# Moving two groups of a modulation product from behind a context block to beside its attention heads

### Which function is being tuned?

```python
def second_block(x, c, ctx, c_ctx, w_mod, b_mod, w_in, ...):
    sc, sc_ctx = jax.nn.silu(c), jax.nn.silu(c_ctx)
    h_ctx = ctx
    for l in range(DEPTH):                                 # DEPTH = 2
        # the modulation: per layer one row of 6 * 1024 for x, one for the context
        sh1, s1, g1, sh2, s2, g2 = jnp.split((sc @ w_mod[l] + b_mod[l])[:, None, :], 6, axis=-1)
        csh1, cs1, cg1, csh2, cs2, cg2 = jnp.split(sc_ctx @ w_mod[l] + b_mod[l], 6, axis=-1)
        hc = modulate(h_ctx, csh1, cs1)
        ...                                                # attention of x and of the context
        x = x + g2 * peer(modulate(x, sh2, s2), peer_wq[l], peer_keys[l], peer_u[l], peer_v[l])
        if not last:
            oc_attn = attend_context(qc, kc, vc)           # 8 heads, 2 tiles of 128 queries
            oc_conv = conformer_conv(uc, ...)              # 31 taps
            h_ctx = h_ctx + cg1 * merge_groups(oc_attn, oc_conv, ...)
            h_ctx = h_ctx + cg2 * peer(modulate(h_ctx, csh2, cs2), ...)
    return rms(x) * final_g

def reference(x, ...):
    return second_block(first_block(x, ...), c_2, ctx_2, ...)
```

### What was edited?

Two of the groups that ran behind the block (6 and 7) change places with later ones in the order: groups 3 to 6 now run beside the heads, after heads 1, 3, 6 and 9, group 7 runs between the two tiles of expert scores, and groups 8 to 11 run behind the block. The homes, the order of the loads, the block's own late weight chunks (4 to 7) and the bias rows follow; the first block's raw taps and its chunks 0 to 3 are asked for in another place among the last groups, and the bias tables of the first block (`bias_pe`) are computed after group 9 instead of group 8.

```diff
--- before.py
+++ after.py
@@ -113,9 +113,9 @@
 
 
 MODS_N, MODP, MODW = 6, 4, D // 4
-MOD_SETUP, MOD_BESIDE = 2, 6
+MOD_SETUP, MOD_BESIDE = 2, 8
 FRONT, SECOND, LOWER, UPPER, TAIL = range(5)
-MOD_HOME = [FRONT, SECOND, SECOND, UPPER, LOWER, LOWER, TAIL, LOWER, UPPER, TAIL, LOWER, UPPER]
+MOD_HOME = [FRONT, SECOND, SECOND, LOWER, UPPER, LOWER, UPPER, LOWER, TAIL, LOWER, UPPER, TAIL]
 
 PAIRED_ROWS = [(0, 4, TOPK), (4, TOPK, 4)]
 PAIRED = sum((a1 - a0) * nb for a0, a1, nb in PAIRED_ROWS)
@@ -571,8 +571,8 @@
         CAT_ORDER = [("O", 0), ("Y", 0), ("Y", 1), ("O", 1)]
 
         CONV_STEP = 12
-        MOD_STEPS = (4, 10)
-        MOD_BETWEEN = 3
+        MOD_STEPS = (1, 3, 6, 9)
+        MOD_BETWEEN = 5
 
         def stream_pe_cols(pe, s, banks, groups, stage):
 
@@ -1688,7 +1688,7 @@
             NB = 3 * P
             HANK = [AR[:, 6 * D + h * NB:6 * D + (h + 1) * NB] for h in range(5)] + [BC["PROJ2"][:, D:D + NB]]
             of_setup = Groups()
-            BIAS_BEHIND = 8
+            BIAS_BEHIND = 9
 
             def setup_pe(pe, banks):
                 s, groups = layers[0], of_setup
@@ -1826,63 +1826,63 @@
 
                 def beside(late_chunk, gates):
                     sp.wait_ge(s.groups_done, groups.of("proj", 1, 1))
+                    mod_load(sp, 3)
+                    sp.wait_ge(s.groups_done, groups.of("u", 7))
                     mod_load(sp, 4)
-                    sp.wait_ge(s.groups_done, groups.of("u", 7))
-                    mod_load(sp, 3)
                     sp.wait_ge(s.groups_done, groups.of("mod", 2))
                     mod_bias(sp, 3)
                     sp.wait_ge(s.groups_done, groups.of("mod", 3))
                     mod_bias(sp, 4)
+                    mod_load(sp, 5)
+                    sp.wait_ge(s.groups_done, groups.of("mod", 4))
+                    mod_bias(sp, 5)
+                    mod_load(sp, 6)
+                    sp.wait_ge(s.groups_done, groups.of("mod", 5))
+                    mod_bias(sp, 6)
+                    late_chunk(4)
+                    late_chunk(5)
+                    sp.wait_ge(s.groups_done, groups.of("mod", 6))
+                    mod_bias(sp, 7)
                     late_chunk(6)
                     late_chunk(7)
-                    sp.wait_ge(s.groups_done, groups.of("mod", 4))
-                    mod_bias(sp, 5)
-                    late_chunk(4)
-                    late_chunk(5)
                     mod_stored_to(sp, 4)
                     gates()
 
                 stream_sp(sp, s, groups, BC, 0, 1, beside, first=1)
                 sp.wait_ge(s.groups_done, groups.of("mix", 1, TT - 1))
-                mod_load(sp, 5)
+                mod_load(sp, 7)
                 for j in range(2):
-                    mod_load_piece(sp, 6, j)
+                    mod_load_piece(sp, 8, j)
                 sp.wait_ge(s.merged_ready, 1 + TT)
                 sp.dma_start(cx_dram, CXF).then_inc(s.stored, 16)
                 sp.wait_ge(s.h_ready, TT)
-                mod_load_piece(sp, 6, 2)
+                mod_load_piece(sp, 8, 2)
                 sp.wait_ge(s.stored, 16)
-                mod_load_piece(sp, 6, 3)
-                sp.wait_ge(s.groups_done, groups.of("mod", 5))
-                mod_bias(sp, 6)
-                mod_load(sp, 7)
+                mod_load_piece(sp, 8, 3)
+                sp.wait_ge(s.groups_done, groups.of("mod", 7))
+                mod_bias(sp, 8)
+                mod_load(sp, 9)
                 sp.wait_ge(s.groups_done, groups.of("pq", TT - 1, 1))
-                mod_load(sp, 8)
-                mod_stored_to(sp, 5)
+                mod_load(sp, 10)
+                mod_stored_to(sp, 7)
                 sp.dma_start(X[:], x_dram).then_inc(x_loaded, 16)
                 sp.wait_ge(s.groups_done, groups.of("ps", TT - 1, 1, 1))
                 sp.wait_ge(layers[0].stored, 16)
                 bias_sp(sp)
-                sp.wait_ge(s.groups_done, groups.of("mod", 6))
-                mod_bias(sp, 7)
-                mod_load(sp, 9)
-                sp.wait_ge(s.groups_done, groups.of("mod", 7))
-                mod_bias(sp, 8)
-                mod_load(sp, 10)
                 sp.wait_ge(s.groups_done, groups.of("mod", 8))
                 mod_bias(sp, 9)
                 mod_load(sp, 11)
                 sp.wait_ge(s.groups_done, groups.of("mod", 9))
                 mod_bias(sp, 10)
+                sp.wait_ge(layers[0].stored, 3 * 16)
+                raw_load(sp, 0)
+                for c in (0, 1):
+                    first_load(sp, c, 0)
                 sp.wait_ge(s.groups_done, groups.of("mod", 10))
                 mod_bias(sp, 11)
-                for c in (0, 1):
-                    first_load(sp, c, 0)
-                sp.wait_ge(layers[0].stored, 3 * 16)
-                raw_load(sp, 0)
-                sp.wait_ge(s.groups_done, groups.of("mod", 11))
                 for c in (2, 3):
                     first_load(sp, c, 0)
+                sp.wait_ge(s.groups_done, groups.of("mod", 11))
                 mod_stored_to(sp, 11)
 
             def context_act(act):
@@ -2527,7 +2527,7 @@
                         if l == 0 and n in (0, 2):
                             pool.wait_ge(layers[1].picks_ready, 1 + n // 2)
                         if l == 0 and n == RING:
-                            pool.wait_ge(layers[1].groups_done, of_context.of("mod", 9))
+                            pool.wait_ge(layers[1].groups_done, of_context.of("mod", L * MODS_N - 1))
                         if n == PICKS + 40:
                             pool.wait_ge(layers[l].groups_done, of_first[l].of("mix", 1, TT - 1))
                             if l:
```

### What did one profiled run look like?

The page is one execution under the profiler, slowest core; times in us unless marked ns, Lnnn a source line. Parts: engine busy times, 40 slices in busy tenths (PEclk is TensorE's granted clock), DMA queues, the critical chain, the costliest instruction groups (busy, mean ns, idle before and its releaser), DMA issues.

```text
span 2939.0 us, 27822 instructions
## 1 busy us (share of the span) xinstructions
PE 2457.6 (84%) x8610; PEld 1396.3 (48%) x8610; DVE 2101.2 (71%) x4478; ACT 818.9 (28%) x2274; POOL 1120.9 (38%) x1121
## 2 busy tenths in 40 slices
PE   6996897987878899979799877768798898877776
PEld 4664464755536576647445433324375444333322
DVE  1659479888875987878587777755456877777654
ACT  1231111000001100013454433334323444433443
POOL 1100444766652576553133433334120333333332
PEclk9987887998988799989899989999998999999999
DMA  8358999999997999983399999999830999999997
GB/s 350 145 189 340 376 414 377 371 411 412 415 403 267 363 396 412 413 297 129 135 412 420 420 420 420 420 419 418 361 122 15 414 420 420 420 420 420 420 421 318
DMA packets 183478, 1038.89 MB, mean 353 GB/s; under 512 B 26971, under 2 KB 28978, under 8 KB 99876
## 3 DMA queue, kind: packets, MB, share of 16 engines
q0 software_dynamic: 147456, 805.37, 67.5%
q1 hardware_dynamic: 35292, 230.38, 19.7%
q10 hardware_dynamic: 584, 1.36, 0.1%
HBM read 1032.60 MB, written 4.44 MB: 353 GB/s over the span
## 4 chain that ended last, share of the span: by engine, by line
DMA 33%; PE 31%; DVE 20%; issue 7%; POOL 5%; ACT 3%; SPq 0%; ACTq 0%; POOLq 0%; DVEq 0%
DMA W<-in_peer_uv,IDX 16%; PE PS L343 13%; PE PS L2710 11%; DMA PROJ<-in_peer_uv,IDX 4%; DMA ROWS<-in_peer_uv,IDX 4%; DVE ROWS L1356 3%; POOL ROWS L2539 3%; DMA ROWS<-in_peer_uv,IDXV 3%; DMA ROWS<-in_peer_uv,COEF 3%; DVE ROWS L2331 2%; DVE PROD L2344 2%; PE PS L2142 2%; PE PS L2132 1%; PE PS L483 1%; DVE W L2846 1%
## 5 line engine op out<-in xcount | busy, mean ns | idle before, releaser
L2710 PE MATMUL PS<-W,SCALE 128*128 128x512 f32 x1120 | 535.7, 621 | 99.8 <-ACT SCALE L2794 99.4
L2846 DVE CUSTOM_DVE_ANT_0 W<-W,PS 128x1024 f32<-128x1024 f32 x280 | 338.1, 1220 | 214.0 <-DMA W<-in_peer_uv,IDX 208.4
L2901 POOL DMA_INDIRECT W<-in_peer_uv,IDX x280 | 267.4, 955 | 405.1 <-PE PS L2710 341.9
L2710 PEld LDWEIGHTS PS<-W,SCALE 128*128 128x128 f32 x1120 | 212.4, 198 | 405.6 <-issue 404.7
L2132 PE MATMUL PS<-XT,W 128*128 128x256 f32 x1408 | 310.1, 381 | 1.7 <-issue 1.6
L2539 POOL DMA_INDIRECT ROWS<-in_peer_uv,IDX x159 | 166.6, 1048 | 363.2 <-DVE IDX L1653 148.9
L2132 PEld LDWEIGHTS PS<-XT,W 128*128 128x128 f32 x1408 | 268.9, 191 | 48.9 <-issue 13.1
L2787 ACT ACTIVATE DOT<-DOT 128x1 f32<-128x1 f32 x512 | 103.6, 202 | 598.0 <-DVE DOT L2846 586.1
L343 PE MATMUL PS<-W,XT 128*128 128x512 f32 (+2 forms) x576 | 231.8, 562 | 25.7 <-issue 18.5
L343 PE MATMUL PS<-XT,W 128*128 128x128 f32 (+1 forms) x1344 | 220.5, 325 | 3.7 <-ACT XT L1076 3.7
L2794 ACT ACTIVATE SCALE<-C,COEF 128x128 f32<-128x128 f32 x512 | 205.6, 402 | 48.2 <-PE PS L2710 1.3
(11 more groups left out here) (422 smaller groups left out, 4087.3 us busy)
## 6 DMA issues: line engine op xcount, KB each, us to landing
W<-in_w_up SPq DMA_DIRECT2D x44, 1024.0 KB
W<-in_w_in SPq DMA_DIRECT2D x21, 2048.0 KB, 11.8
W<-in_w_mod SPq DMA_DIRECT2D x7, 4096.0 KB, 12.8
W<-in_w_down SPq DMA_DIRECT2D x22, 1024.0 KB
W<-in_peer_wq SPq DMA_DIRECT2D x6, 2048.0 KB, 9.0
W<-in_w_o SPq DMA_DIRECT2D x6, 2048.0 KB, 11.5
W<-in_w_out SPq DMA_DIRECT2D x4, 2048.0 KB, 11.0
ROWS<-in_w_mod SPq DMA_DIRECT2D x5, 1024.0 KB, 12.4
```

The source lines that it names most:

```text
L2710: ins = nc.tensor.matmul(PS[:, SUMS2[t] + h, :], SCALE[:, n % NSCALE, :], v_of(n)[:, h * 512:(h + 1) * 512], start=m == 0, stop=m == PICKS ...
L2846: nc.vector.tensor_tensor_reduce(u_of(n), u_of(n), h_of(t), 1.0, 0.0, ALU.mult, ALU.add, DOT[:, t, m:m + 1]).then_inc(s.rows_used, 1)
L2901: nc.gpsimd.indirect_dma_start(pair_slot(n), None, in_pairs, bass.IndirectOffsetOnAxis(IDX[:, t, m:m + 1], 0),).then_inc(pair_signal(fetch ...
```

### What were the times without the change?

| what | value |
|---|---|
| time of the profiled execution | 2941.17 us |
| its span | 2939.0 us |
| TensorE matmuls (PE), busy | 2457.6 us, 84% |
| VectorE (DVE), busy | 2101.2 us, 71% |
| ScalarE (ACT), busy | 818.9 us, 28% |
| GpSimd (POOL), busy | 1120.9 us, 38% |
| DMA | 1038.89 MB, 353 GB/s over the span |
| a load of `w_mod` into `W` | 4096 KB, 12.8 us from issue to landing |
| a load of `w_mod` in pieces | 1024 KB each, 12.4 us from issue to landing |

### What was predicted before the run?

The row stream's start, after the context block's end, was taken as the bound, carrying through almost one to one: 16 us won behind the block minus 5 beside the heads, 11 us off, giving 2932 us, range 2921 to 2945.

### What happened to the run time?

Run time went up by 0.82%.

The changed kernel takes 2968.79 us, the median of ten runs (2962.25 to 2977.7), against 2944.76 us for the kernel before (2935.98 to 2953.33, ten runs): a ratio of 1.0082, with a 95% interval of 1.0064 to 1.0101. It is 24 us slower where 12 us less were forecast. The profiled execution took 2969.04 us, its span is 2966.9 us.

A forecast was written before the change was run, and what follows sets the result against it.

The forecast's parts named there:

- The step that failed: Behind the context block: DMA engines stay nearly full, so an earlier start carries through to the end almost one to one.
- The sum up to the start: First 315 us, before the table-row stream starts: 16 us won less 5 us charged, 11 us off.
- 16 us net behind the block: Behind the scores: groups 9 to 11 follow in place of 7 to 11, 20 us go, some 4 come back.
- 5 us beside the heads: Charge for four groups instead of two beside twelve heads: 18 us of slack, 17 taken, possible 2 us bias-row wait.
- first stand behind the block: Old tail's 16.76 us stand at 246.41: TensorE waits for a bias row queued behind a 4 MB load; expected to stay.
- 4 us were charged: Behind the block: some 4 us come back because the last bias row stands behind the raw taps and two weight chunks.
- The bias row that was feared there: Beside the heads: group 3 at step 1 may wait some 2 us for its bias row behind group 4's load.
- The rival that was named: TensorE's clock falls earlier, heads lose 12 us or more, picks slide; about 2942 us. Chance within 0.3%: 0.35.

### Why was the prediction wrong?

**The main cause of the 24 us** is a part of the diff that the forecast passed over: the first block's weight chunks 2 and 3 (4 MB) are asked for ahead of the last modulation group and no longer behind it. With these two loads alone put back behind the last group, and every moved group left in its new place, the kernel took 2930.6 us against 2940.5 us for the kernel before (ratio 0.9958, 0.9941 to 0.9975), that is, some 34 us less than the change as it stands (24.0 us lost against 9.9 us won, by the medians).

**The step that failed** is the sentence that the DMA engines stay nearly full behind the context block, so that an earlier start carries through to the end almost one to one. The start was earlier as forecast (the first fetch behind the last group at 305.2 us, before at 315.7), but what runs beside the first fetches was changed with it. Before, the two chunks and the fetches shared the DMA engines (77.3% of the engines' time to the loads and 22.4% to the fetches from 316 to 332 us). After, the fetches had them alone (102.6% to the fetches from 330 to 380 us). In that stretch ScalarE copied TensorE's products 13 to 37 us after they were done, TensorE stood 17.4 us and then crept, and the last projection copy came at 418.6 us where it had come at 397.3. VectorE had run through the 42 dot products that it does ahead of the projections and waited 47.8 us; GpSimd, at most 13 rows ahead of VectorE, issued nothing from 376 to 426 us; and from 400 to 420 us the DMA engines moved 126 GB/s where they had moved 416. So the full DMA engines were no limit that simply moves along: what filled them had changed, and later in the same layer they stood two thirds idle. Where the loads keep their place, the step holds: with the two chunks put back, the first fetch came 9.3 us earlier than in the kernel before and the time was 9.9 us less.

That the fetches have a part in the late copies is shown by holding them: with the fetches of the changed kernel stopped from the 21st on until six products were done, the copies followed their products at the usual 6.87 us, and when the fetches were let go, a copy came 22.3 us behind that step and matmuls 2.8 us apart; the time was 2949.9 us (ratio 1.0037, 1.0017 to 1.0057).

**The sum up to the start came out by luck.** It gave 16 us net behind the block less 5 us beside the heads, 11 in all, and the first fetch came 10.5 us earlier. But from the first stand behind the block to the end of the last group 54.4 us passed, against 60.2 before: 5.8 us were won and not 16. Two groups fewer did save time, but the last bias row, now behind the raw taps and two chunks, cost a stand of 14.9 us (1.5 us before), where 4 us were charged, and the first stand was 2.2 us longer. That first stand was also misread: the bias row that TensorE waits for at 246.41 us was not merely queued behind a load, SyncE asked for it only at 257.89 us, behind twelve loads of bias tables (242.33 to 257.84 us). The other 7.8 us come from a term that the sum left out: before, the raw taps landed so late that GpSimd's first fetch came 9.1 us after the last group; asked for earlier, they had landed, and it came 1.2 us after it.

**What was right.** Beside the heads some us were lost and not more: 2.8 to 3.1, of 5 charged. The bias row that was feared there cost TensorE no stand, group 3 began at 105.5 us right behind a head's matmuls; but behind it VectorE, which had set the pace, was busy for 4.2 us from 107 to 115 us, against 7.8 us before. The time forecast, 2932 us, is close to what the moved groups give when the two chunks stay behind the last group (2930.6 us), though not by the forecast's terms.

**The rival that was named** for no gain, a clock that falls earlier under the extra matmuls, did not come: the granted clock from 96 to 165 us was 0.88 of full speed after and 0.78 before, and it fell to 0.50, the lower of its two levels (1.2 and 2.4 GHz), some 10 us later: at about 155 us, with TensorE busy for 3.1 of the 5 us ahead of that, where it had fallen at about 145 us, with 4.2 of 5 us busy. The rival that came was not on the list. Nor was it out of sight: in the kernel before, the second layer of the first block shows ScalarE waiting 29.9 and 17.9 us for late products (the first 23.6 us behind the step of 6.87 us):

```profile
854.12 0.59 ACT L2256 COPY PROJ<-PS 128x512 f32<-128x512 f32 x1 [29.89 <-remote]
872.55 1.07 ACT L2256 COPY PROJ<-PS 128x512 f32<-128x512 f32 x2 [17.85 <-remote]
```

**What stays open** is what holds the products up. Reads of PSUM by VectorE are not needed for it: with VectorE's early dot products taken from SBUF ScalarE still waited 15.5 and 22.6 us for products, one of them done at a moment when a load took most of the DMA engines' time (71.2% from 345 to 350 us). But the late copies set in later, chunk 4 was asked for 36.6 us earlier than in the changed kernel, the last projection copy came 15.2 us earlier, and most of the loss was regained (2942.9 us, ratio 1.0007, 0.9983 to 1.0031). Why they set in later was not found; GpSimd's issues of fetches were slower at places in that run too, so reads of PSUM may still play a part.

So it is shown that the moved loads cost the time and that the fetches have a part in the late copies, but not that the copies are late because the DMA engines carry fetches alone. A rival that no run separates is GpSimd's issuing: TensorE is back at its pace 2.7, 5.7 and 3.0 us after the end of GpSimd's last issue of the stretch (at 378.93 us in the changed kernel, at 407.47 with the fetches held for a time, at 380.91 with the dot products from SBUF), each time while the fetches still in the queue fill the DMA engines. Issuing alone does not do it either: in the kernel before GpSimd issued a fetch every 1.28 us from 336 to 349 us, the fetches had the engines alone from 335 to 350 us, and of the copies only one, at 357.9 us, was late, by 2.2 us.

Late code is unlikely: in the changed kernel no code packet was moved from 330 to 380 us, and TensorE was back at its pace at 378.93 us, ahead of the next code packet, between 383 and 386 us. The Trainium skill, "Runtime: NRT & Kernel Launch", section "Instruction fetch mechanics", says that each sequencer fetches its next block of code over a DMA queue of its own while it runs the current one; the trace shows such packets at other times (one between 310 and 315 us, the next between 383 and 386 us), and none that TensorE waited for here. Whether the matmuls' results or only their signals are late can't be told from these traces, since the ends of matmuls are modelled.

### What carries over to other kernels?

When a change moves work, list every transfer whose place in the queue moves with it, and ask what will then run side by side with what, not only when each lands. A load that lands early takes its traffic away from the place where it stood, and a stream of fetches that is left alone on the DMA engines can cost more than the wait that was saved. Where one engine must do a fixed count of early steps ahead of a wait, as VectorE's 42 dot products here, letting it run faster only brings it to the wait sooner; the stream behind it starves there. And hold a forecast against the trace term by term: here the start came 10.5 us earlier where 11 were forecast, with 5.8 in the place of 16 and 7.8 from a term that was not in the sum.

### What did the runs show of the hardware?

While row fetches of 4 KB had the DMA engines to themselves (some 410 GB/s), ScalarE copied TensorE's products 13 to 37 us after they were done in the changed kernel, and TensorE's own matmuls inside one product, for which the profile shows no wait, came 2.1 us (a pair of 128x512) or 2.8 us (one of 128x128) apart in place of 0.9 us a pair and 0.2 us each. All five kernels show it in the second layer of the first block (ScalarE idle for 20 to 30 us before a copy). It set in some 10 us after the fetches were left alone in the changed kernel, hardly at all in 15 us of fetches alone in the kernel before, and with the dot products from SBUF once while a load ran beside them, so what sets it off is open. It ended within 6 us of GpSimd's last issue, while the fetches in the queue still filled the engines. VectorE was hardly touched in the same stretch (18.75 us busy of 20 from 340 to 360 us).

In the kernel before and with the two chunks put back, with loads of the other queue beside the fetches at the start of the first layer, the copies were on time or within 3 us of it, and the loads took the larger part. The Trainium skill, "DMA: Bandwidth & Descriptors", section "Queues, rings and completion order", says that each DMA engine goes round between the queue rows that have work, one packet at a time. The trace agrees that both queues move on side by side, 77.3% to 22.4% of the engines' time from 316 to 332 us in the kernel before. That TensorE's products come late beside such fetches is measured here alone.
